# Moving the second head's state products behind one more key projection in an eight-core hybrid decoder layer

## The chip, the cores and the metric

The kernel runs on all 8 cores of one Trainium2 chip, one batch row per core, with no exchange between cores. The metric is the device time in microseconds of the slowest core. Engines are called as the profile calls them: PE (TensorE), ACT (ScalarE), DVE (VectorE), POOL (GpSimd), and SP, which here only issues DMAs.

## What is computed

One decoder layer on x of 4096 tokens by 1024 per core. After an RMS norm, one input projection of 4096 columns gives eight blocks of 512: query, key, value and gate of an attention branch (aq, ak, av, ag) and query, forget, input and gate of a gated linear recurrence, HGRN2 (Q, F, V, G). The recurrence has four heads of 128:

```python
cum = jnp.cumsum(log_f, axis=3)                # within a chunk
q_dec = q * jnp.exp(cum)
k_inv = k * jnp.exp(-cum)
att = where(causal, q_dec @ k_inv^T, 0)
o_intra = att @ v
o = q_dec @ state + o_intra                    # per chunk
state = dec[..., None] * state + k_end^T @ v
```

Each head's output is normed and gated, joined with the attention branch (dilated sliding windows) and multiplied by an output projection; a residual sum and a last RMS norm follow.

## The kernel before

The kernel has three phases. In the first, which the change touches, all projections and the whole recurrence are computed, in 8 stages (`for st in range(NST)`) of 512 tokens. A later phase does the attention, the last one the output projection and norm. The order of work on each engine is written out by hand; engines are tied only by semaphores, and each engine runs its list in order.

On PE a stage is a list of calls. `proj(st, kind, u, evicted)` is one projection tile: 8 matmuls of 512 columns into one of three rotating PSUM banks `pp` (the bank used three projections earlier must have been copied out). Between projections stand the small products of the four heads, h = 0 to 3:

- `k_tr(st, h)` transposes `kinv` of head h into `ptr`; it waits for DVE's `kinv` (`s_kinv`) and for ACT's copy of the last transposes.
- `intra(st, h)` (line 516) makes the scores of head h in `pa`; it waits for `kinv`, for POOL's `qdec` (`s_qdec`), and until `pa` has been read.
- `state_in(st, h)` (line 529, matmuls of L536) makes the four state products of head h in the single bank `pkv`; it waits for ACT's copy `kT` and until DVE's four state updates of the head before have read `pkv` (`s_U`, 4i + 4).
- `outputs(st, h)` (line 539, L548 and L549) makes the outputs of head h in `po`; it waits for the masked scores `attm` (DVE) and for all four scaled states `stB` (POOL).
- `norm_sum(st, h)` sums squares of the outputs, in `pa`.

DVE's list in a stage holds, around the change: `states(0)`, `masked(1)`, `products(3)`, `states(1)`, `masked(2)`, `states(2)`. `states(h)` is four updates of L979 (the last one writes `stC`), `masked(h)` is L959 and L960, `products(h)` makes `kinv` (L948). The last update of a head also waits for the first `stB` of that head.

POOL's list: `decayed_query(0)`, `decayed_query(1)`, `state_b(0)`, `decayed_query(2)`, `state_b(1)`, `decayed_query(3)`, `state_b(2)`, `state_b(3)`. `decayed_query` makes `qdec` (L1080), `state_b` makes four `stB` (L1072), the last three each behind one update of DVE.

ACT copies the projections out (key projections into `kst`, L689), makes the exponentials `E`, the copy `kT` (L751) and the squares. SP stores `kst` to memory in the order of the heads.

Of the kernel before, what the change touches and what calls it, by code (L numbers as in the profile page):

```python
# [71 lines left out]
def build(S=4096):  # L72
# [31 lines left out]
    with stack:  # L104
        def sem(name):
            return stack.enter_context(nc.semaphore(name))
# [193 lines left out]
        s_kst = sem("kst")  # L300
# [59 lines left out]
        def gidx(st, k, u):  # L360
            return st * 32 + SLOT[k, u]
# [99 lines left out]
        def pe_p(e):  # L461
            free = {}

            def bank(name):
                if name in free:
                    e.wait_ge(*free[name])

            def proj(st, k, u, evicted):
                gi = gidx(st, k, u)
                b = gi % 3  # L470
                bank(b)
                free[b] = evicted
                if st == 0 and k != "F":
                    e.wait_ge(s_W[k], 32)
                act = hnT[st % 2]
                for dc in range(8):
                    if k in ("V", "av"):
                        ins = e.matmul(out=pp[b][:], lhsT=act[:, dc, u * 128:(u + 1) * 128], rhs=W[k][:, dc, :], start=(dc == 0), stop=(dc == 7))  # L478
                    else:
                        ins = e.matmul(out=pp[b][:], lhsT=W[k][:, dc, u * 128:(u + 1) * 128], rhs=act[:, dc, :], start=(dc == 0), stop=(dc == 7))  # L480
                ins.then_inc(s_pj, 1)

            def first_forget():
                for m in range(2):
                    e.wait_ge(s_WF[m], 16)
                    for h in range(3):
                        b = gidx(0, "F", h) % 3
                        if m == 0:
                            bank(b)
                            free[b] = (s_TH, h + 1)  # L490
                        for dc in range(4 * m, 4 * m + 4):
                            ins = e.matmul(out=pp[b][:], lhsT=W["F"][:, dc, h * 128:(h + 1) * 128], rhs=hnT[0][:, dc, :], start=(dc == 0), stop=(dc == 7))
                        if m == 1:
                            ins.then_inc(s_pj, 1)
                proj(0, "F", 3, (s_TH, 4))

            def x_tr(st, j):
                n = 4 * st + j
                e.wait_ge(s_hn, n + 1)
                b = tr_bank(st, j)  # L500
                bank(b)
                free[b] = (s_hnT, n + 1)
                for dc in range(8):
                    ins = e.transpose(out=tr_tile(st, j)[:, dc * 128:(dc + 1) * 128], in_=hn[n % 2][:, dc * 128:(dc + 1) * 128], identity=identb[:])  # L504
                ins.then_inc(s_tr, 1)

            def k_tr(st, h):
                i = 4 * st + h
                e.wait_ge(s_kinv, i + 1)
                bank("tr")  # L510
                free["tr"] = (s_kT, i + 1)
                for j in H4:
                    ins = e.transpose(out=ptr[:, j * 128:(j + 1) * 128], in_=kinv[i % 2][:, j * 128:(j + 1) * 128], identity=identb[:])
                ins.then_inc(s_kt, 1)

            def intra(st, h):
                i = 4 * st + h
                e.wait_ge(s_kinv, i + 1)
                e.wait_ge(s_qdec, i + 1)
                bank("pa")  # L520
                free["pa"] = (s_attm, 2 * i + 2)
                for a in range(0, 512, 128):
                    e.matmul(out=pa[0:64, a:a + 64], lhsT=kinv[i % 2][:, a:a + 64], rhs=qdec[:, h, a:a + 64], start=True, stop=True)
                for a in range(0, 512, 128):
                    m, b = a + 64, a + 128
                    ins = e.matmul(out=pa[:, m:b], lhsT=kinv[i % 2][:, a:b], rhs=qdec[:, h, m:b], start=True, stop=True)
                ins.then_inc(s_pa, 1)

            def state_in(st, h):
                i = 4 * st + h  # L530
                e.wait_ge(s_kT, i + 1)
                e.wait_ge(s_Vt, 4 * st + 4)
                bank("pkv")
                free["pkv"] = (s_U, 4 * i + 4)
                for c in H4:
                    ins = e.matmul(out=pkv[:, c, :], lhsT=kT[i % 2][:, c, :], rhs=Vt[:, c, h * 128:(h + 1) * 128], start=True, stop=True)  # L536
                ins.then_inc(s_pkv, 1)

            def outputs(st, h):
                i = 4 * st + h  # L540
                b = i % 2
                bank(("po", b))
                free["po", b] = (s_Y1, i + 1)
                e.wait_ge(s_attm, 2 * i + 2)
                e.wait_ge(s_stB, 4 * i + 4)
                for j in H4:
                    js = slice(j * 128, (j + 1) * 128)
                    e.matmul(out=po[b][:, js], lhsT=Vt[:, j, h * 128:(h + 1) * 128], rhs=attm[b][:, j, :], start=(j == 0), stop=False)  # L548
                    ins = e.matmul(out=po[b][:, js], lhsT=stB[b][:, j, :], rhs=qdec[:, h, js], start=False, stop=(j == 3))  # L549
                ins.then_inc(s_po, 1)  # L550

            def norm_sum(st, h):
                i = 4 * st + h
                e.wait_ge(s_SQ, i + 1)
                bank("pa")
                free["pa"] = (s_LNR, i + 1)
                e.matmul(out=pa[:], lhsT=onesb[:], rhs=SQ[:], start=True, stop=True).then_inc(s_sum, 1)
# [4 lines left out]
            for st in range(NST):  # L562
                more = st + 1 < NST
                e.wait_ge(s_hnT, 4 * st + 4)
                if st == 0:
                    first_forget()
                else:
                    for h in H4:
                        proj(st, "F", h, (s_TH, 4 * st + h + 1))
                for h in H4:  # L570
                    proj(st, "Q", h, (s_QS, 4 * st + h + 1))
                for j in H4:
                    proj(st, "V", j, (s_Vt, 4 * st + j + 1))
                proj(st, "aq", 0, (s_qst, 4 * st + 1))
                proj(st, "aq", 1, (s_qst, 4 * st + 2))
                k_tr(st, 0)
                proj(st, "aq", 2, (s_qst, 4 * st + 3))
                k_tr(st, 1)
                intra(st, 0)
                proj(st, "aq", 3, (s_qst, 4 * st + 4))  # L580
                state_in(st, 0)
                proj(st, "ak", 0, (s_kst, 4 * st + 1))
                k_tr(st, 2)
                intra(st, 1)
                proj(st, "ak", 1, (s_kst, 4 * st + 2))
                state_in(st, 1)
                proj(st, "ak", 2, (s_kst, 4 * st + 3))
                outputs(st, 0)
                k_tr(st, 3)
                intra(st, 2)  # L590
                proj(st, "ak", 3, (s_kst, 4 * st + 4))
                state_in(st, 2)
                norm_sum(st, 0)
                proj(st, "av", 0, (s_vst, 4 * st + 1))
                outputs(st, 1)
                intra(st, 3)
                proj(st, "av", 1, (s_vst, 4 * st + 2))
                state_in(st, 3)
                norm_sum(st, 1)
                proj(st, "av", 2, (s_vst, 4 * st + 3))  # L600
                outputs(st, 2)
                proj(st, "av", 3, (s_vst, 4 * st + 4))
                norm_sum(st, 2)
                outputs(st, 3)
                proj(st, "G", 0, (s_SG, 4 * st + 1))
                norm_sum(st, 3)
                proj(st, "G", 1, (s_SG, 4 * st + 2))
                proj(st, "G", 2, (s_SG, 4 * st + 3))
                if more:
                    x_tr(st + 1, 0)  # L610
                proj(st, "G", 3, (s_SG, 4 * st + 4))
                if more:
                    x_tr(st + 1, 1)
                proj(st, "ag", 0, (s_sgA, 4 * st + 1))
                if more:
                    x_tr(st + 1, 2)
                proj(st, "ag", 1, (s_sgA, 4 * st + 2))
                if more:
                    x_tr(st + 1, 3)
                proj(st, "ag", 2, (s_sgA, 4 * st + 3))  # L620
                proj(st, "ag", 3, (s_sgA, 4 * st + 4))
# [1208 lines left out]
```

## Time and profile before

| what | value |
|---|---|
| time, median of 3 runs | 946.49 us (944.21 to 946.53) |
| time of the profiled execution | 944.24 us |
| its span, slowest core (core 0) | 942.6 us; the cores lie from 936.1 to 942.6 us |
| PE busy | 844.1 us, 90% |
| ACT busy | 607.9 us, 64% |
| DVE busy | 596.2 us, 63% |
| POOL busy | 433.4 us, 46% |
| mean granted clock of PE, core 0 | 0.974 |

The span runs from the first to the last instruction of the slowest core. An engine's busy share is a mean over phases with different limits; the first phase with the recurrence ends at about 568 us. PE is nearly full there, and each idle stretch of PE has a row that names what ended it.

### The profile page before, as it was taken

Reading aid. Unit: us, or ns where it says so; the run is one execution under the profiler, and the core shown is the slowest. Engines: PE = TensorE matmul, PEld = TensorE weight load, DVE = VectorE, ACT = ScalarE, POOL = GpSimd, SP = SyncE. Lnnn points to the kernel's source line nnn. Section 1 sums busy time; section 2 is a strip of 40 time slices with the busy share of each in tenths; the row PEclk is TensorE's granted clock in tenths of the full one; section 3 lists DMA queues with packets and bytes.
Section 4 is the critical chain, followed back from the end, with each engine's and each line's share of the span. In section 5 each row is a group of like instructions: output and inputs, shape, how many; then the busy total and the mean of one; then the engine's idle time right before and its main releaser. Section 6 shows DMA issues by size and latency. Waiting matters only on the chain.

```text
span 942.6 us, 20336 instructions; the slowest of 8 cores (936.1 to 942.6 us)
## 1 busy us (share of the span) xinstructions
PE 844.1 (90%) x5792; PEld 453.3 (48%) x5792; DVE 596.2 (63%) x888; ACT 607.9 (64%) x966; POOL 433.4 (46%) x474
## 2 busy tenths in 40 slices
PE   1789999999999999999999997787798888799996
PEld 1334445445445445444454444554466566544443
DVE  5256556475476476464660734889887777787666
ACT  3435557467467466565664667988899889854444
POOL 4215345635455366257154474565687586500000
PEclk9989999999999999999999998989899999999999
DMA  8996411513315215125112456567786772689997
GB/s 174 169 201 153 159 56 68 168 35 102 123 46 160 59 58 168 40 74 159 42 66 77 118 163 173 102 129 180 203 206 169 172 173 71 194 258 299 300 276 302
DMA packets 126874, 137.85 MB, mean 146 GB/s; under 512 B 67120, under 2 KB 108848, under 8 KB 126256
## 3 DMA queue, kind: packets, MB, share of 16 engines
q1 hardware_dynamic: 106816, 108.90, 39.7%
q0 software_dynamic: 10112, 12.58, 8.6%
q10 hardware_dynamic: 9840, 15.08, 5.5%
q8 instruction: 52, 0.85, 0.4%
q14 instruction: 54, 0.44, 0.2%
HBM read 104.55 MB, written 42.47 MB: 156 GB/s over the span
## 4 chain that ended last, share of the span: by engine, by line
PE 60%; DVE 12%; ACT 10%; issue 10%; DMA 6%; DVEq 1%; POOL 1%; ACTq 0%; SPq 0%; another core or an unknown queue 0%; POOLq 0%
PE pp L480 26%; PE pO L1518 7%; PE pc L1465 6%; PE pc L1467 6%; PE pp L478 5%; PE psc L1487 4%; DMA W_aq<-w_in 4%; ACT P L1548 4%; DVE CUM L925 4%; ACT Pa L1548 2%; PE ptr L504 1%; DVE accF L1612 1%; DVE Y1b L1623 1%; ACT E L736 1%; DMA xt<-x 1%
## 5 line engine op out<-in xcount | busy, mean ns | idle before, releaser
L1548 ACT ACTIVATE P<-psc 128x1024 bf16<-128x1024 f32 (+2 forms) x128 | 114.6, 955 | 15.6 <-PE psc L1487 15.4
L1080 POOL TENSOR_TENSOR qdec<-QS,E 128x512 bf16<-128x512 f32 x32 | 46.5, 1452 | 147.1 <-ACT E L739 111.6
L1487 PE MATMUL psc<-qTb,kTb 64*128 64x128 bf16 (+1 forms) x936 | 81.5, 287 | 27.0 <-ACT P L1548 16.1
L917 DVE CAST Vt<-pp 128x512 bf16<-128x512 f32 x32 | 21.4, 686 | 107.2 <-PE pp L478 106.7
L1518 PE MATMUL pO<-P,V 128*128 128x128 bf16 (+1 forms) x752 | 75.8, 247 | 11.1 <-ACT LNRb L1563 4.6
L1072 POOL TENSOR_SCALAR stB<-stS,gt 128x128 bf16<-128x128 f32 x96 | 56.3, 600 | 58.8 <-DVE stS L979 58.8
L1669 POOL TENSOR_SCALAR_AFFINE_SELECT P<-P 128x512 bf16<-128x512 bf16 x64 | 55.0, 864 | 59.7 <-ACT P L1548 59.7
L1088 POOL TENSOR_TENSOR yh<-Y,SG 128x512 bf16<-128x512 f32 x32 | 50.2, 1598 | 60.1 <-ACT SG L675 60.1
L1487 PEld LDWEIGHTS psc<-qTb,kTb 64*128 64x128 bf16 x936 | 43.1, 124 | 57.1 <-issue 52.3
L1518 PEld LDWEIGHTS pO<-P,V 128*128 128x128 bf16 x752 | 53.4, 103 | 31.9 <-issue 28.9
L1465 PE MATMUL pc<-WO,yT 128*128 128x512 bf16 x256 | 65.7, 379 | 0.0
L1467 PE MATMUL pc<-WO,yhl 128*128 128x512 bf16 x256 | 65.7, 379 | 0.0
L480 PE MATMUL pp<-hnT,W_aq 128*128 128x512 bf16 x256 | 62.0, 392 | 3.2 <-DMA W_aq<-w_in 3.2
L1725 ACT ACTIVATE junkc<-zt 128x1024 bf16<-128x1024 f32 x32 | 33.9, 1058 | 46.4 <-DVE zt L1751 46.4
L480 PE MATMUL pp<-hnT,W_G 128*128 128x512 bf16 x256 | 60.7, 386 | 0.8 <-DMA W_G<-w_in 0.7
L1595 DVE TENSOR_TENSOR P<-P,msk 128x1024 bf16<-128x1024 bf16 x64 | 48.7, 765 | 20.1 <-ACT P L1548 20.1
L1623 DVE SCALAR_TENSOR_TENSOR Y1b<-accF,CST,Rrb 64x512 f32<-64x512 f32 x64 | 59.2, 925 | 2.5 <-ACT Rrb L1567 1.5
L877 DVE SCALAR_TENSOR_TENSOR hn<-xt 128x1024 bf16<-128x1024 f32 x28 | 46.6, 1664 | 22.2 <-PE ptr L504 15.4
L480 PE MATMUL pp<-hnT,W_ak 128*128 128x512 bf16 x256 | 60.5, 379 | 0.0
L478 PE MATMUL pp<-W_av,hnT 128*128 128x512 bf16 x256 | 60.5, 379 | 0.0
L478 PE MATMUL pp<-W_V,hnT 128*128 128x512 bf16 x256 | 58.2, 387 | 2.0 <-DMA W_V<-w_in 2.0
L1605 DVE COPY acc<-pO 128x1024 f32<-128x1024 f32 x32 | 38.7, 1218 | 33.4 <-PE pO L1518 33.4
(154 smaller groups left out, 1890.8 us busy)
## 6 DMA issues: line engine op xcount, KB each, us to landing
zt<-x SPq DMA_DIRECT2D x32, 512.0 KB, 12.1
out<-zt SPq DMA_DIRECT2D x32, 512.0 KB, 12.4
xt<-x ACTq DMA_DIRECT2D x24, 512.0 KB, 5.6
V<-v_scr SPq DMA_DIRECT2D x14, 768.0 KB, 9.0
v_scr<-vst SPq DMA_DIRECT2D x32, 192.0 KB, 1.9
qk_scr<-qst SPq DMA_DIRECT2D x32, 128.0 KB, 1.9
qk_scr<-kst SPq DMA_DIRECT2D x32, 128.0 KB, 1.9
yh_scr<-yh SPq DMA_DIRECT2D x32, 128.0 KB, 4.5
```

Source lines behind the costliest of these rows:

```text
L478: ins = e.matmul(out=pp[b][:], lhsT=act[:, dc, u * 128:(u + 1) * 128], rhs=W[k][:, dc, :], start=(dc == 0), stop=(dc == 7))
L480: ins = e.matmul(out=pp[b][:], lhsT=W[k][:, dc, u * 128:(u + 1) * 128], rhs=act[:, dc, :], start=(dc == 0), stop=(dc == 7))
L1072: e.tensor_scalar(out=stB[i % 2][:, c, :], in0=src, scalar1=gt[:, h, c:c + 1], scalar2=None, op0=ALU.mult).then_inc(s_stB, 1)
L1088: e.tensor_tensor(out=yh[h][:], in0=Y1[h][:], in1=SG[:, h, :], op=ALU.mult).then_inc(s_yh, 1)
L1465: e.matmul(out=bank_c(n, dh)[:], lhsT=yT[:, c, n * 128:(n + 1) * 128], rhs=WO[:, c, cols], start=(c == 0), stop=False)
L1467: ins = e.matmul(out=bank_c(n, dh)[:], lhsT=yhl[st][:, h, j:512:4], rhs=WO[:, 4 + h, cols], start=False, stop=(h == 3))
L1487: ins = e.matmul(out=like(t[:, hh, col:col + w], qs[1]), lhsT=kTb[s % 2][hp, ks], rhs=query_ap(qTb[s % 2], hh * 64, *qs), start=True, stop ...
L1518: ins = e.matmul(out=out, lhsT=vb[:, hh * 64:hh * 64 + 128], rhs=like(prob(gp)[:, hh, col:col + w], dims), start=g in opens and n_ == 0, s ...
L1548: e.activation(out=cols_of(prob(g)[:], g), in_=cols_of(psc[ring_of_unit[g] % 2][:], g), func=AF.Exp, scale=0.125).then_inc(s_exp, 1)
L1595: e.tensor_tensor(out=t, in0=t, in1=m, op=ALU.mult).then_inc(s_mskD, 1)
L1623: e.scalar_tensor_tensor(out=Y1b[hp, :], in0=accF[n % 2][hp, hh, :], scalar=CST[hp, C_AW + c:C_AW + c + 1], in1=Rrb[hp, :], op0=ALU.mult, ...
L1669: ins = e.affine_select(out=same, in_=same, pattern=[[0, 2], [0, 2], [1, 128]], compare_op=ALU.is_ge, fill=0.0, base=0, channel_multiplier=-1)
```

## The change

The call `state_in(st, 1)`, the state products of the second head, moves from ahead of the third key projection `proj(st, "ak", 2, ...)` to behind it, so that it stands directly ahead of `outputs(st, 0)`. Nothing is added or removed, and no wait, tile or size changes. It holds in all 8 stages, 32 matmuls in all.

```diff
                 proj(st, "ak", 1, (s_kst, 4 * st + 2))
+                proj(st, "ak", 2, (s_kst, 4 * st + 3))
                 state_in(st, 1)
-                proj(st, "ak", 2, (s_kst, 4 * st + 3))
                 outputs(st, 0)
                 k_tr(st, 3)
                 intra(st, 2)
```

## Rows read from the trace of the kernel before

**Rows 1.** PE's waits, whole span: line, releaser: us in total, times, longest.
```profile
PE pkv L536 <- DVE stC L979: 8.0, 7, 1.3
```

**Rows 2.** The chain that ended last, in order of time, third stage: start, us, what.
```profile
208.92 0.14 issue
...
209.44 1.73 PE pp L480 x8
```

**Rows 3.** Timeline of PE, third stage: start, us, engine, line [idle before, releaser].
```profile
205.32 0.38 PE L513 MATMUL ptr<-identb,kinv 128*128 128x128 bf16 x4 [0.54 <-DVE kinv L948]
...
206.01 1.89 PE L480 MATMUL pp<-hnT,W_ak 128*128 128x512 bf16 x8
209.06 0.38 PE L536 MATMUL pkv<-Vt,kT 128*128 128x128 bf16 x4 [1.16 <-DVE stC L979]
209.28 1.89 PE L480 MATMUL pp<-hnT,W_ak 128*128 128x512 bf16 x8
...
211.45 0.39 PE L513 MATMUL ptr<-identb,kinv 128*128 128x128 bf16 x4
211.77 0.31 PE L523 MATMUL pa<-qdec,kinv 128*64 128x64 bf16 x4
...
213.86 0.39 PE L536 MATMUL pkv<-Vt,kT 128*128 128x128 bf16 x4
214.09 0.38 PE L557 MATMUL pa<-SQ,onesb 128*128 128x512 bf16 x1
```

**Rows 4.** Timeline of POOL, third stage.
```profile
207.64 1.76 POOL L1072 TENSOR_SCALAR stB<-stS,gt 128x128 bf16<-128x128 f32 x3 [5.07 <-DVE stS L979]
209.37 1.93 POOL L1080 TENSOR_TENSOR qdec<-QS,E 128x512 bf16<-128x512 f32 x1
```

**Rows 5.** Timeline of DVE, third stage.
```profile
204.38 0.69 DVE L948 SCALAR_TENSOR_TENSOR kinv<-TH,E 128x512 bf16<-128x512 f32 x1 [0.45 <-ACT E L736]
...
209.49 0.67 DVE L948 SCALAR_TENSOR_TENSOR kinv<-TH,E 128x512 bf16<-128x512 f32 x1
210.09 0.33 DVE L979 SCALAR_TENSOR_TENSOR stS<-stC,gt,pkv 128x128 f32<-128x128 f32 x1
...
211.98 0.35 DVE L979 SCALAR_TENSOR_TENSOR stC<-stS,gt,pkv 128x128 f32<-128x128 f32 x1 [0.65 <-POOL stB L1072]
...
212.82 0.41 DVE L960 TENSOR_TENSOR attm<-pa,trib 128x256 bf16<-128x256 f32 x1
...
214.56 0.35 DVE L979 SCALAR_TENSOR_TENSOR stS<-stC,gt,pkv 128x128 f32<-128x128 f32 x1 [1.34 <-PE pkv L536]
```

**Rows 6.** Timeline of all engines, fourth stage.
```profile
274.98 1.27 POOL L1080 TENSOR_TENSOR qdec<-QS,E 128x512 bf16<-128x512 f32 x1
275.11 1.69 DVE L948 SCALAR_TENSOR_TENSOR kinv<-TH,E 128x512 bf16<-128x512 f32 x1
...
277.06 0.39 PE L513 MATMUL ptr<-identb,kinv 128*128 128x128 bf16 x4
```

**Rows 7.** Timeline of all engines, first stage.
```profile
70.80 1.89 PE L480 MATMUL pp<-hnT,W_ak 128*128 128x512 bf16 x8
...
72.77 0.38 PE L536 MATMUL pkv<-Vt,kT 128*128 128x128 bf16 x4
...
73.09 1.92 POOL L1080 TENSOR_TENSOR qdec<-QS,E 128x512 bf16<-128x512 f32 x1
...
75.49 0.31 PE L523 MATMUL pa<-qdec,kinv 128*64 128x64 bf16 x4
```

**Rows 8.** Timeline, last stage: the same two instructions.
```profile
538.15 1.92 POOL L1080 TENSOR_TENSOR qdec<-QS,E 128x512 bf16<-128x512 f32 x1
...
540.54 0.31 PE L523 MATMUL pa<-qdec,kinv 128*64 128x64 bf16 x4
```

**Rows 9.** Timeline of POOL, attention phase: two mask instructions that PE waits for.
```profile
658.70 3.02 POOL L1656 TENSOR_SCALAR_AFFINE_SELECT Pa<-Pa 128x1024 bf16<-128x1024 bf16 x2
```

**Rows 10.** Timeline of PE: behind those masks.
```profile
661.95 0.70 PE L1518 MATMUL pO<-Pa,V 128*128 128x128 bf16 x5 [0.29 <-POOL Pa L1656]
```

## The prediction

> **What bounds the kernel now.** I read the table of waits first, to see whether the place of the change costs PE anything. It does: the state products (L536) stand seven times idle for DVE's last state update `stC`, 8.0 us in total, at most 1.3 us at once, and this is the largest wait inside the recurrence [rows 1]. No row of that table names POOL's `qdec` as a releaser. Then the chain of waits in order of time: it runs in the third stage through `stC`, ended at 208.92, and 0.14 us of signalling into `state_in(1)` on PE, and on through the projection behind it [rows 2]. So in this stretch the recurrence's chain across DVE sets the pace, and behind it PE does again: from `state_in(1)` on PE issues back to back, apart from bubbles of 0.1 us. In the code the phase hands over to the attention behind ACT's last copies of projections, which follow PE. Time won on PE here and kept to the end of the stage therefore comes off the total, once per stage.
>
> Last I laid the timelines of PE, POOL and DVE side by side, since the question is which wait ends last once this one is gone.
>
> **The change, step by step, in the third stage.** `proj(ak,1)` starts at 206.01; a projection holds PE's issue for 1.73 us [rows 2], so PE is free at 207.74 and today stands until 209.06 [rows 3]. That is 1.32 us.
>
> Step 1, the projection: it needs a bank that ACT emptied long before, so it starts at 207.74 and PE is free at 209.47. Its copy `kst` and SP's store of it come earlier too; ACT is idle there and nothing queues behind them.
>
> Step 2, the state products: `stC` ends at 208.92, so they no longer wait. They issue from 209.47, which is 0.41 us later than today, and take 0.22 us (209.06 to 209.28) [rows 3]. Whoever needs them is DVE's `states(1)`. From first state product to first update it takes 0.70 us (213.86 to 214.56) [rows 3, 5], so the update could start at 210.17 instead of 210.09, where it now follows `kinv`. In the other stages the same sum gives 0 to 0.2 us. The last update of that head stands 0.65 us for POOL's `stB` anyway [rows 5], which covers it; `masked(2)` ends at 213.23, and its reader, the norm sum, comes at 214.09 [rows 3, 5], so there is more cover behind. Cost: nothing, while the lateness of `states(1)` stays under about 0.5 us. Queued behind it on DVE are `masked(2)` and `states(2)`.
>
> Step 3, `outputs(0)`: they would issue at 209.69 and need the last `stB` of head 0, ready at 209.40 (207.64 + 1.76) [rows 4], so they just pass, or wait 0.1 to 0.2 us. Their eight matmuls take 0.44 us (209.28 + 1.73 to 211.45) [rows 3].
>
> Step 4, `k_tr(3)`: free at 210.13, but it needs `kinv` of head 3, which ends at 210.16, and signalling from DVE to PE costs 0.25 us (205.07 to 205.32) [rows 3, 5]. It starts at 210.41 instead of 211.45. So far 1.04 us are won.
>
> Step 5, `intra(2)`: this is where it ends. It needs `qdec` of head 2, and POOL makes that only behind `state_b(0)`, from 209.37 to 211.30 [rows 4]. Today `intra(2)` starts at 211.77 [rows 3], 0.47 us after `qdec` ended, and never waited. Neither POOL's start nor its length depends on what moves: `state_b(0)` follows `states(0)`, whose input `pkv` comes from an instruction ahead of the change. So `intra(2)` can start no earlier than 211.30 plus the signalling. The gain of a stage is not 1.32 us but 0.47 us less that delay.
>
> The delay from POOL to PE has few rows. Nearest is the attention phase: masks end at 661.72 (658.70 + 3.02), PE starts at 661.95, so 0.23 us, and the row's own idle time says 0.29 [rows 9, 10]. DVE to PE gives 0.14 [rows 2] and 0.25 us. I take 0.25, nearest to the POOL rows, with ends at 0.14 and 0.29. That leaves 0.22 us a stage, between 0.18 and 0.33.
>
> **All stages.** The distance from the end of `qdec` of head 2 to `intra(2)` is 0.48 us in the first stage (75.01 to 75.49) [rows 7], 0.47 in the last [rows 8], and 0.46 to 0.48 in the five others of the same kind: they repeat to the hundredth. In the first stage the wait for `stC` is only some 0.24 us (72.53 to 72.77) [rows 7], so PE itself allows 75.25, which happens to be the same; gain 0.23.
>
> The fourth stage is different. There POOL's `qdec` took 1.27 us and DVE's `kinv` 1.69, instead of 1.93 and 0.67 [rows 4, 5, 6]: the two ran into each other and the other one lost. `kinv` ended at 276.80, and `k_tr(3)` started at 277.06, 0.26 us later, which is the signalling alone [rows 6]. So `k_tr(3)` sits on its dependence already, and the gain there is 0.
>
> Sum: 0.23 + 6 x 0.22 + 0 = 1.55, taken as 1.6 us. It is kept: behind `intra(2)` PE has no wait for another engine's data in the stage that is tighter than that, and ACT, DVE and POOL start each next stage from PE's projections, so the whole pattern shifts. The profiled execution would go from 944.24 to 942.6 us. It lies 2.25 us under the median of the runs, so the forecast for the median is 946.49 - 1.6 = 944.9 us.
>
> **A rule beside it.** The collision is seen in the trace: in the fourth stage POOL won, in the others DVE won, although POOL's row starts 0.12 us ahead in the third stage and 0.13 ahead in the fourth. The Trainium skill, "SBUF — State Buffer", section on who interferes with whom, says that a DVE instruction with two SBUF inputs and a GpSimd instruction that reads SBUF exclude each other, and that the first to issue holds the port for its whole length. By that rule, taken with the recorded starts, POOL should win in every stage; the trace shows that in one stage of eight on this core, while the lengths fit the exclusion. What it would give is the third rival below.
>
> **The rivals.**
>
> First, the whole stall goes: 8.0 us of waits off [rows 1], 946.49 - 8.0 = 938.5 us. For it speaks that the named wait is certain to vanish. Against it stands step 5: POOL's order puts `qdec` of head 2 at 211.30 and no edit moves it. It would need `intra(2)` not to wait for `qdec`, and the code has that wait. 2 in 100; a part of it, over 0.3% by some slack that I misread, 8 more.
>
> Second, slower: the later state products. DVE runs `states(1)`, `masked(2)`, `states(2)` in order, and a late `pkv` holds all three. The place is `states(1)`. Up to about 0.5 us of lateness is eaten by the wait for `stB`, and 0.4 us more by the distance of `masked(2)` to the norm sum (213.23 + 0.25 against 213.87 in the new order). It decides from a lateness of 0.9 us on; beyond 0.22 us more each stage would be longer than before. The sum gives 0.0 to 0.2 us in seven stages and more in the first only: there the state products come at 70.80 + 3.46 = 74.26 instead of 72.77 [rows 7], the update at 74.96 instead of 73.80 (1.03 us behind the products, as in the third stage), 1.16 us late, which costs at most that stage's 0.23. Were every stage 0.6 us past the point, 8 x (0.6 - 0.22) = 3.0 us would be lost: 949.5 us. 3 in 100.
>
> Third, no change at all, because `kinv` of head 3 loses to `qdec` in all stages. Then `qdec` ends 0.66 us earlier, but `kinv` 1.0 us later and `k_tr(3)` starts where it does today, as the fourth stage shows [rows 6]. Gain 0: 946.5 us. Nothing that decides the collision moves with the edit, so 8 in 100, with mixtures of both.
>
> The forecast itself, a gain of 0.18 to 0.33 us in seven stages, has 79 in 100. The median of three runs differs by more than that gain: the runs shown span 2.3 us.
>
> **How the numbers follow.** 0.3% is 2.8 us, about what a measurement of this kernel can tell from no change. The bounds of the delay give 7 x 0.18 = 1.3 and 7 x 0.33 = 2.3 us, so 944.2 to 945.2 us; with no gain 946.5. Adding how far runs scatter about their median (some 1 us up, 2 us down) the range is 942.3 to 947.3 us. Faster by over 0.3%: the first rival whole or in part, and the upper bound of the gain with scatter, 13 in 100. Slower: the second rival and scatter, 4. Within 0.3%: the rest, 83.
>
> **What the profile after would show.** The wait `pkv` for `stC` at L536 gone or near it. In its place a new row, PE `pa` L523 waiting for POOL `qdec`, about 0.8 us in each of seven stages, near 5 us in total, and the wait of `ptr` for `kinv` longer by some 0.25 us a stage. `intra(2)` 0.25 us after `qdec` of head 2 ends, instead of 0.47. Stages shorter by 0.2 us, not by 1.3. Chain of waits through POOL's `qdec` where it now has `stC`. Wrong would be: `intra(2)` starting as late after `qdec` as now (then signalling is 0.47 and nothing is won); stages longer by more than 0.1 us; or a wait at `outputs(0)` for `stB` over 0.5 us.

## The result and the profile after

The changed kernel took 943.11 us in the median of 20 runs, the kernel before 945.54 us; the ratio of the two is 0.9971, with a 95% interval of 0.9959 to 0.9983. That is 1.6 to 3.9 us less. Two more comparisons, made with the experiments, gave 0.9970 (0.9952 to 0.9988) and 0.9982 (0.9971 to 0.9993). The gain is real, and small beside the 8.0 us of waits that stood at this place. (Runs in which the cores of one die held a lower clock, four of the changed kernel's 20, are left out of every ratio and of every median that follows; without them the changed kernel's median is 942.63 us.)

The page of the changed kernel, slowest core (core 7):

```profile
span 941.0 us, 20336 instructions; the slowest of 8 cores (930.5 to 941.0 us)
...
PE 839.9 (89%) x5792; PEld 453.4 (48%) x5792; DVE 596.2 (63%) x888; ACT 610.0 (65%) x966; POOL 433.5 (46%) x474
```

From its table of PE's waits, in the same columns as [rows 1]:

```profile
PE ptr L513 <- DVE kinv L948: 5.5, 9, 1.1
PE pa L523 <- POOL qdec L1080: 4.5, 6, 0.7
```

The row of `pkv` waiting for `stC` is gone. In its place stands one that did not exist before: `intra(2)` waiting for POOL's `qdec`, 4.5 us in six stages, and the wait for `kinv` is longer (5.5 us instead of 3.6). The third stage on PE, to be laid beside [rows 3]:

```profile
204.98 3.62 PE L480 MATMUL pp<-hnT,W_ak 128*128 128x512 bf16 x16
208.44 0.39 PE L536 MATMUL pkv<-Vt,kT 128*128 128x128 bf16 x4
208.66 0.22 PE L548 MATMUL po<-attm,Vt 128*128 128x128 bf16 x1
...
209.32 0.38 PE L513 MATMUL ptr<-identb,kinv 128*128 128x128 bf16 x4
210.45 0.28 PE L523 MATMUL pa<-qdec,kinv 128*64 128x64 bf16 x4 [0.74 <-POOL qdec L1080]
```

Two projections now run as one block of 16 matmuls, the state products and the outputs follow without a pause, the transposes wait a little for `kinv`, and then PE stands. POOL and DVE in the same stage, beside [rows 4] and [rows 5]:

```profile
206.54 1.76 POOL L1072 TENSOR_SCALAR stB<-stS,gt 128x128 bf16<-128x128 f32 x3 [5.08 <-DVE stS L979]
208.27 1.93 POOL L1080 TENSOR_TENSOR qdec<-QS,E 128x512 bf16<-128x512 f32 x1
```

```profile
208.39 0.67 DVE L948 SCALAR_TENSOR_TENSOR kinv<-TH,E 128x512 bf16<-128x512 f32 x1
209.14 0.35 DVE L979 SCALAR_TENSOR_TENSOR stS<-stC,gt,pkv 128x128 f32<-128x128 f32 x1
...
210.88 0.35 DVE L979 SCALAR_TENSOR_TENSOR stC<-stS,gt,pkv 128x128 f32<-128x128 f32 x1 [0.50 <-POOL stB L1072]
```

POOL's two groups are the same to the hundredth: 1.73 us apart, 1.76 and 1.93 long. `qdec` ends at 210.20, `intra(2)` starts at 210.45, so the signalling is 0.25 us. `kinv` ends at 209.06, the transposes start at 209.32, 0.26 later. DVE's update starts 0.08 us after `kinv` is over, where it used to follow at once [rows 5]. The chain of waits, in order of time, now goes through POOL:

```profile
208.27 1.94 POOL qdec L1080
210.21 0.24 issue
210.45 0.28 PE pa L523 x4
```

The fourth stage, beside [rows 6]:

```profile
273.64 1.27 POOL L1080 TENSOR_TENSOR qdec<-QS,E 128x512 bf16<-128x512 f32 x1
273.77 1.69 DVE L948 SCALAR_TENSOR_TENSOR kinv<-TH,E 128x512 bf16<-128x512 f32 x1
...
275.71 0.38 PE L513 MATMUL ptr<-identb,kinv 128*128 128x128 bf16 x4 [1.15 <-DVE kinv L948]
```

Here POOL's instruction keeps its length and DVE's is the long one, before and after. The wait on PE that the changed order uncovers is 1.15 us, against an idle of 1.16 us that it removed.

The cleanest measure is the distance between `intra(2)` of the second stage and of the last, as it is free of the start of the kernel, of the attention phase and of the spread between cores. In the changed kernel, core 7:

```profile
144.92 0.28 PE L523 MATMUL pa<-qdec,kinv 128*64 128x64 bf16 x4 [0.75 <-POOL qdec L1080]
...
538.28 0.29 PE L523 MATMUL pa<-qdec,kinv 128*64 128x64 bf16 x4 [0.75 <-POOL qdec L1080]
```

That is 393.36 us, and on the other seven cores 393.19 to 393.26. Before it was 394.48 to 394.53 on all eight (146.03 to 540.54 on core 0, [rows 8]). The difference is 1.1 to 1.3 us over six stages. Single stages shortened by 0.19 to 0.26 us. The fourth is the exception: 0.11 us on cores 0 to 3 (core 0: 65.70 to 65.59 us), and 0.01 to 0.03 us on cores 4 to 7.

### The profile page after: what moved, and what is told of

The parts are those of the page before. It is cut to its first block, busy times and chain, and to the rows that moved or that the text cites. A ratio compares the mean times of both kernels' runs of the same rounds, so it can differ in the third digit from the quotient of the medians.

```text
span 941.0 us, 20336 instructions; the slowest of 8 cores (930.5 to 941.0 us)
## 1 busy us (share of the span) xinstructions
PE 839.9 (89%) x5792; PEld 453.4 (48%) x5792; DVE 596.2 (63%) x888; ACT 610.0 (65%) x966; POOL 433.5 (46%) x474
## 4 chain that ended last, share of the span: by engine, by line
PE 59%; DVE 11%; ACT 11%; issue 10%; DMA 7%; POOL 2%; DVEq 1%; ACTq 0%; SPq 0%; POOLq 0%
PE pp L480 25%; PE pO L1518 8%; PE pc L1465 6%; PE pc L1467 6%; PE pp L478 5%; PE psc L1487 5%; DMA W_aq<-w_in 4%; ACT P L1548 4%; DVE CUM L925 3%; ACT Pa L1548 1%; PE ptr L504 1%; POOL qdec L1080 1%; DVE Y1b L1623 1%; ACT E L736 1%; DVE accF L1612 1%
## 5 line engine op out<-in xcount | busy, mean ns | idle before, releaser
L1751 DVE TENSOR_TENSOR zt<-pc,zt 128x512 f32<-128x512 f32 x64 | 43.5, 687 | 26.1 <-PE pc L1467 26.1
```

## The experiments

The theory under test: PE's wait for the state update has been traded for a wait for `qdec` of head 2, which POOL ends at a time that the edit does not move. Its rival: something else behind the outputs (PE's own work, `kinv`, late updates on DVE) sets the pace.

**e1, the change again.** The changed kernel itself, to size the gain.

> The changed kernel itself, timed again beside the kernel before. Pinned theory (the intra-chunk scores of head 2 can start no earlier than 0.25 us after POOL's qdec): stages two to eight take 1.3 us less together than before, as in the profile already seen, some 1.7 us with the first two, so ratio 0.9982. If the first comparison's 2.4 us (945.5 to 943.1) was no scatter, something behind the recurrence is shorter too and the ratio is 0.9974.

Measured: 943.07 us, ratio 0.9970 (0.9952 to 0.9988); the distance over six stages was 393.2 us on seven cores. With e10 below, the three ratios are 0.9971, 0.9970 and 0.9982. The first two are nearer to the larger size, the third is exactly the smaller one, 1.7 us; each of the three intervals holds both sizes, so they do not decide between them.

**e2, half of one `qdec`.** Half of the decayed queries of head 2 is left out in all stages but the first.

```diff
-                e.tensor_tensor(out=qdec[:, h, :], in0=QS[:, h, :], in1=E1[i % 2][:], op=ALU.mult).then_inc(s_qdec, 1)
+                n = 256 if h == 2 and st else 512
+                e.tensor_tensor(out=qdec[:, h, :n], in0=QS[:, h, :n], in1=E1[i % 2][:, :n], op=ALU.mult).then_inc(s_qdec, 1)
```

> The changed kernel with POOL's qdec of head 2 made over 256 of its 512 columns in every stage but the first, so that half of that head's decayed queries stay those of the first stage: it leaves work out to shorten one suspected wait. Pinned theory: qdec of head 2 takes about 1.3 us instead of 1.93 and ends 0.6 us earlier, the intra-chunk scores of head 2 follow it by 0.25 us, and six stages gain 0.6 us each, 3.7 us under the changed kernel (about 5.4 under before, ratio 0.994). In the fourth stage, where kinv is what is late, gain about 0.6 too if POOL lets go of the port earlier. Rival (PE's own instructions or DVE's kinv set the pace behind the outputs): no gain over the changed kernel, ratio 0.998.

Measured: 939.17 us in four runs, ratio 0.9933 (0.9908 to 0.9957), 3.9 us under e1, where 3.7 was expected. Over six stages it is 3.2 us (390.0 against 393.2). The third stage on core 0 shows POOL's shorter instruction and PE behind it:

```profile
205.01 1.39 POOL L1081 TENSOR_TENSOR qdec<-QS,E 128x256 bf16<-128x256 f32 x1
```

```profile
206.65 0.28 PE L523 MATMUL pa<-qdec,kinv 128*64 128x64 bf16 x4 [0.21 <-POOL qdec L1081]
```

It is 0.54 us shorter, PE starts 0.25 us after its end (206.40), and the wait fell from 0.74 to 0.21 us. The theory holds and the rival is out: shortening one POOL instruction, which no row of the kernel before named as a releaser of PE, is worth more than the change.

**e3, state products behind the outputs.** They come 0.45 us later than in the changed kernel.

```diff
-                state_in(st, 1)
                 outputs(st, 0)
+                state_in(st, 1)
```

> The changed kernel with the second head's state products behind the first head's output products instead of ahead of them: they come 0.45 us later, the outputs 0.22 us earlier. Cover theory (DVE's update of head 1 may be up to about 0.5 us late, since its last update waits for POOL's stB): the update is 0.5 to 0.65 us late, PE's waits for qdec stay, time as the changed kernel, ratio 0.998 to before. Rival (the late state products were already costing something): each stage 0.2 to 0.4 us longer, ratio 1.000 to 1.001.

Measured: 943.05 us, ratio 0.9973 (0.9958 to 0.9987), level with e1, and the distance over six stages is 393.23 us, the same. DVE's update waits for them, and it costs nothing:

```profile
202.88 0.35 DVE L979 SCALAR_TENSOR_TENSOR stS<-stC,gt,pkv 128x128 f32<-128x128 f32 x1 [0.57 <-PE pkv L536]
```

**e6, state products behind the scores too.** 2.4 us later than in the changed kernel.

```diff
-                state_in(st, 1)
                 outputs(st, 0)
                 k_tr(st, 3)
                 intra(st, 2)
+                state_in(st, 1)
```

> The changed kernel with the second head's state products moved further still, behind the scores of head 2: 2.4 us later than in the changed kernel. Cover theory (0.9 us of lateness of DVE's update is free, all beyond it is lost one for one): the update is 2.5 us late, so the norm sum of head 0 comes 1.6 us later in each of eight stages, total 13 us over the changed kernel, about 956 us, ratio 1.011. Rival (the cover is larger, as DVE has slack until the next stage): under 3 us over the changed kernel, ratio 0.998 to 1.001.

Measured: 949.68 us, ratio 1.0059 (1.0040 to 1.0079); the distance over six stages is 401.1 to 401.3 us, so 1.3 us a stage are lost, where 1.6 was expected, and by the ratios of e6 and e1 about 8 us in all instead of 13. The slower rival of the prediction is a real mechanism. PE's waits name two places, the state products of head 2 and, behind them, the norm sum (core 1, the slowest; then its third stage):

```profile
PE pkv L536 <- DVE stC L979: 3.9, 8, 0.5
PE pa L557 <- DVE attm L960: 2.2, 8, 0.3
```

```profile
209.96 0.28 PE L523 MATMUL pa<-qdec,kinv 128*64 128x64 bf16 x4 [0.74 <-POOL qdec L1080]
...
213.58 0.38 PE L557 MATMUL pa<-SQ,onesb 128*128 128x512 bf16 x1 [0.27 <-DVE attm L960]
```

```profile
211.00 0.35 DVE L979 SCALAR_TENSOR_TENSOR stS<-stC,gt,pkv 128x128 f32<-128x128 f32 x1 [2.42 <-PE pkv L536]
```

The first update of head 1 starts 1.04 us behind the scores of head 2; in the changed kernel it starts 1.31 us ahead of them (209.14 against 210.45). So it is 2.35 us late. The wait of the last update for `stB` absorbs 0.33 us of that (0.50 us in the changed kernel, 0.17 here), and the distance from the end of the mask of head 2 to the norm sum absorbs 0.70 (0.85 us in the changed kernel, 0.15 here). That is a cover of 1.0 us where the prediction had 0.9, and the remaining 1.3 us are the loss.

**e7, `qdec` of head 2 first on POOL.** POOL idles 5 us ahead of the scaled states of head 0, and the input of `qdec` is ready in that time.

```diff
-                state_b(st, 0)
                 decayed_query(st, 2)
+                state_b(st, 0)
```

> The changed kernel with POOL making qdec of head 2 before the scaled states of head 0, at a time when POOL idles 5 us and the input is ready. Port theory (a POOL instruction that reads SBUF and a DVE instruction with two SBUF inputs exclude each other): qdec starts 0.3 us ahead of DVE's last scan, which then takes about 2.3 us instead of 1.22; the state updates of head 0, kinv of head 3 and the last transposes come 1.0 us later; the wait for qdec is gone but the one for kinv grows to 1.3 us. Sum 0.2 us a stage slower than the changed kernel, 944 to 945 us, ratio 0.999. Rival (no exclusion, only the order of POOL's list mattered): the wait for qdec goes and nothing replaces it, 0.8 us a stage, 937 us, ratio 0.991.

Measured: 943.38 us, ratio 0.9987 (0.9973 to 1.0000), stages 0.27 to 0.3 us longer than in the changed kernel and the fourth 0.05 (six stages 394.7 us), as the port theory says. The third stage, core 0:

```profile
200.08 1.28 POOL L1080 TENSOR_TENSOR qdec<-QS,E 128x512 bf16<-128x512 f32 x1 [3.75 <-ACT gt L744]
200.14 2.29 DVE L925 TENSOR_TENSOR_SCAN CUM<-RST,CUM 128x512 f32<-128x512 f32 x1
```

POOL began 0.06 us earlier and held its 1.28 us; the scan behind it, 1.22 us long when it runs alone, took 2.29. No wait for `qdec` is left on PE, and these two stand instead (core 0), the first of them the very wait that the change had removed:

```profile
PE pkv L536 <- DVE stC L979: 4.3, 7, 0.7
PE ptr L513 <- DVE kinv L948: 5.6, 15, 0.8
```

**e8, `qdec` behind the cumulative sum.** As e7, with `e.wait_ge(s_CUM, i + 2)` ahead of `qdec` of head 2, to keep it clear of the scan.

> As e7_qdec_first, but POOL's qdec of head 2 also waits until DVE has finished the last cumulative sum (s_CUM), so that it runs beside state updates that take only one input from SBUF. Port theory: scan stays at 1.22 us, qdec ends near 1.3 us after that sum instead of 4.1, the scaled states of head 0 end 0.9 us later and the outputs of head 0 wait for them; the scores of head 2 come 0.15 us a stage earlier than in the changed kernel, total about 942 us, ratio 0.996. Rival (no exclusion): e7 and e8 differ by less than 1 us.

Measured: 952.33 us, ratio 1.0086 (1.0066 to 1.0106). The scan did keep its 1.22 us, but the forecast missed by 10 us, mostly for a reason of its own: `state_b(0)` is four instructions, and I had counted only three as moved. The first scaled state, made in the idle time before, now also stood behind `qdec`, and PE's outputs waited for the fourth (core 0):

```profile
PE po L548 <- POOL stB L1072: 10.7, 8, 1.3
```

Stages are 0.7 us longer than in the changed kernel instead of 0.15 shorter, which makes some 7 of the 10 us; where the other 3 went was not found. The run says nothing against the theory, and little for it.

**e9, `kinv` ahead of a mask on DVE.** This tests the exclusion itself.

```diff
-                masked(st, 1)
                 products(st, 3)
+                masked(st, 1)
```

> The changed kernel with one swap in DVE's list: kinv of head 3 ahead of the masking of head 1, so that kinv starts 0.66 us earlier and is over before POOL's qdec of head 2 should begin. Port theory: kinv now meets the last scaled state of head 0 on POOL instead of qdec; the two engines' instructions on the shared port still stand one behind the other, so qdec of head 2 ends within 0.1 us of where it ends now and the stages keep their 65.5 us; only the fourth stage, in which kinv lost to qdec by 1.0 us, may gain up to 0.8. Time as the changed kernel within 1 us, ratio 0.996 to 0.998. Rival (only kinv and qdec disturb one another, the small state instructions do not count): qdec takes 1.27 us, ends 0.66 us earlier, 0.6 us a stage, 939 us, ratio 0.993.

Measured: 942.28 us, ratio 0.9981 (0.9967 to 0.9995), level with e10 by the ratio (0.9982). POOL in the third stage, core 0:

```profile
203.96 2.27 POOL L1072 TENSOR_SCALAR stB<-stS,gt 128x128 bf16<-128x128 f32 x3 [5.08 <-DVE stS L979]
206.20 1.26 POOL L1080 TENSOR_TENSOR qdec<-QS,E 128x512 bf16<-128x512 f32 x1
```

`qdec` fell from 1.93 to 1.26 us, as the rival says, but the three scaled states ahead of it grew from 1.76 to 2.27: the delay moved to another instruction of POOL. From the first of them to the end of `qdec` it is 3.50 us instead of 3.66, so stages are 0.15 us shorter, a little more than the 0.1 expected, and the fourth 0.4. Over six stages that is 1.1 us (392.1 against 393.2). The medians differ by as much (942.28 against 943.25 us), but neither the ratios nor the spans averaged over all cores (937.3 against 937.2 us) do, so the total does not show it.

**e4 and e5, filling the wait.** If PE must stand until `qdec` ends, a projection can run there. In e4 the fourth key projection goes ahead of the last transposes, and the later small products are packed so that they end at the same projection.

```diff
                 outputs(st, 0)
+                proj(st, "ak", 3, (s_kst, 4 * st + 4))
                 k_tr(st, 3)
                 intra(st, 2)
-                proj(st, "ak", 3, (s_kst, 4 * st + 4))
                 state_in(st, 2)
-                norm_sum(st, 0)
                 proj(st, "av", 0, (s_vst, 4 * st + 1))
+                norm_sum(st, 0)
+                proj(st, "av", 1, (s_vst, 4 * st + 2))
                 outputs(st, 1)
                 intra(st, 3)
-                proj(st, "av", 1, (s_vst, 4 * st + 2))
                 state_in(st, 3)
-                norm_sum(st, 1)
                 proj(st, "av", 2, (s_vst, 4 * st + 3))
+                norm_sum(st, 1)
                 outputs(st, 2)
```

> The changed kernel with the fourth key projection pulled ahead of the last transposes and the scores of head 2, the state products of head 2 directly behind these scores, and each later attention-value projection one place earlier in the small products, so that 1.73 us of PE work fills the wait for qdec. Pinned theory: the waits of PE for qdec (0.75 us in six stages), for kinv ahead of the last transposes (0.25 us, and 1.3 us in the fourth stage) are covered; 1.1 us a stage, 7 to 8 us under the changed kernel, 9 to 10 under before, ratio 0.990. Rival (a wait further down takes their place: the outputs of head 2 or 3 for stB, or the fifth projection for a bank that ACT empties later): part of it comes back, ratio 0.993 to 0.998, and the trace names that wait.

Measured: 948.4 us (six stages 396.7), ratio 1.0036 (1.0019 to 1.0052), slower than both kernels. The waits for `qdec` are gone, and one row carries the loss:

```profile
PE pa L557 <- ACT SQ L758: 12.7, 8, 3.1
```

It is the rival of that run, with a wait that I had not named: the norm sum of head 2 stands for ACT's square, which sits in ACT's list behind the small statistics and a copy. e5 moves that square up:

```diff
                 norm(st, 1)
+                square(st, 2)
                 if more and st:
                     x_rstd(st + 1)
                 values_a(st, 2)
-                square(st, 2)
```

> e4_projection_ahead with one more edit: on ScalarE the square of head 2's outputs goes directly behind the norm of head 1, ahead of the small norm statistics of the next stage and the third attention-value copy. In e4 the norm sum of head 2 waited 1.2 to 1.4 us a stage for that square, which sat behind them. Theory of e4 (the wait for qdec was filled, but its time was given back at this one square): the square starts about 1.06 us earlier, the norm sum waits 0.3 us, stages go from 66.1 to some 65.0 us, total 8 us under e4, near 940 us, ratio 0.994, and this beats the changed kernel by 3 us. Rival (the small products packed this way meet the next wait at once: the outputs of head 3 for stB, or the gate copies): 944 to 946 us, ratio 0.998 to 1.000.

Measured: 940.50 us, ratio 0.9955 (0.9934 to 0.9975), with six stages in 391.5 us. Neither `qdec` nor the square is among PE's waits any more; 4.5 us for `kinv` of head 2 remain.

**e10 and e11, side by side.**

> The changed kernel, for a comparison on one chip with e11_best_again: ratio 0.997 to 0.998 to before.

> e5_projection_ahead_square once more, beside the changed kernel: stages of 65.2 us instead of 65.5, which over eight stages is 2 to 3 us under the changed kernel; ratio 0.995 to before. If e5's 941.0 was a lucky draw, it is level with e10.

Measured on one chip: the change 943.25 us, ratio 0.9982 (0.9971 to 0.9993); e5's kernel 941.25 us, ratio 0.9961 (0.9947 to 0.9976). The best version is 2.0 us faster than the change and 4.0 us faster than the kernel before (945.22 us); the two intervals overlap from 0.9971 to 0.9976, so its lead over the change rests also on the stages, 391.5 against 393.2 us over six of them on every core.

## Why the prediction came out as it did

The forecast was 944.9 us and a gain of 1.6 us; measured were 943.11 us and gains of 2.9, 2.3 and 2.0 us between the medians, or 2.7, 2.8 and 1.7 us by the ratios. About 0.95 us of the distance between 944.9 and 943.11 is chance in the base: the forecast set out from 946.49 us, the median of three runs, and that of twenty is 945.54. That the profiled execution came out at 942.61 us, where 942.6 was forecast, is luck: executions of the changed kernel lie between 940.11 and 946.53 us. With that scatter the time by itself says little for the mechanism. The stages do: it was as described.

- Steps 1 to 3 hold. The state products no longer wait, the update on DVE starts 0.08 us after `kinv`, and its last one still stands for `stB` (0.50 us). The outputs did not wait for the scaled states in any stage: the table of PE's waits has no such row.
- Step 4 holds: transposes 0.26 us after `kinv`. The row for this wait was expected to grow by 0.25 us in each stage; it grew by 1.9 us, of which 1.15 is the fourth stage, and the line of the third stage shows no idle time at all.
- Step 5 holds and is the whole case: the signalling from POOL to PE, which I took as 0.25 us between 0.14 and 0.29, is 0.25 (0.24 in the chain). The new row was expected at about 0.8 us in seven stages, near 5 us; it is 0.75 in six stages, 4.5 us. The seventh is the first stage, where PE itself comes just as late: there `intra(2)` started 0.25 us behind `qdec` on five cores, and 0.54 to 4.50 behind it on the other three.
- The fourth stage: the forecast of nothing fits cores 4 to 7 (0.01 to 0.03 us). On cores 0 to 3 it gained 0.11, 0.07 of it because the scores now follow the transposes by 0.34 us, where they followed by 0.41 before; on cores 4 to 7 that was 0.32 before.
- A term that the sum had at nothing: scores that waited reach the next projection in 0.34 us (210.45 to 210.79), where it took 0.37 (211.77 to 212.14). So a stage gains 0.25 us and not 0.22. The sum for six stages was 5 x 0.22 + 0 = 1.1 us, with this term 1.25; the trace has 1.1 to 1.3. With the first two stages about 1.7 us are explained, an estimate, as the first stage differs from core to core.
- The rest of the 2.9 us of the first comparison was not found in a place. Spans averaged over all eight cores, instead of the slowest, fell by 2.1 us beside e1 (937.8 against 939.9) and by 2.1 beside e10 (937.2 against 939.3). From the last stage's `intra(2)` to the end of the span a core takes 401.7 to 405.3 us before (mean of the eight 403.3), and in three executions of the changed kernel 398.1 to 405.1, with means of 400.9, 403.1 and 402.3: the executions of one kernel differ there by 2 us. The rest is thus nearer to 0.4 us than to 1.2, and it stays open whether anything beyond 1.7 us is there.
- The first rival, 8.0 us, failed for the reason given. The rule that I set beside the trace, "SBUF — State Buffer" of the Trainium skill on who interferes with whom: that the two exclude each other is borne out by e7 and e9. That the first to issue keeps the port fits the scan in e7; for `kinv` and `qdec` the recorded start of POOL is 0.12 us ahead and DVE still wins in seven stages of eight on core 0, so a recorded start on POOL is no proof that it held the port. The 0.13 us that the prediction read for the fourth stage is rounding: unrounded, the distance is 0.123 us there and 0.128 in the third.
- The slower rival had the right place; its threshold was 0.9 us and came out as 1.0 (e6). The wait for `stB` covered less than counted (0.33 us instead of 0.5), the distance of the mask to the norm sum more (0.70 instead of 0.4).

## What to carry over

A wait's total in a table says how long the engine stood, and not what removing the wait gives: here 8.0 us stood, and the stages gave about 1.7. What it does give is the distance from today's start of the next instructions to their own inputs, and that is read from the timelines of the other engines, whether they are named as releasers or not: here 0.47 us less 0.25 of signalling, in place of 1.32. To get the rest, either the late input has to come earlier (e2) or work has to stand in front of it (e5), and each such move must be followed through every list behind it, as e4 and e8 show.

## What was not expected of the hardware

The exclusion between DVE and POOL moves rather than vanishes: with `kinv` started earlier (e9) POOL's `qdec` took 1.26 us instead of 1.93, but the three scaled states ahead of it took 2.27 instead of 1.76, so of 0.67 us only 0.16 were won. And which engine wins repeats, though the recorded starts do not tell it. In the second to the eighth stage `qdec` starts 0.11 to 0.13 us ahead of `kinv` on all eight cores, before and after; DVE wins in all of these stages but the fourth, and there POOL wins on every core. In the first stage the distance varies, and where the two met with 0.20 us or more between their starts POOL won (before on cores 3 and 7, after on core 5).
